# Delta rule: two buffers for the spread diagonal blocks, a residual tile, another order of work

## The diff under test

The diagonal blocks of even and odd steps go to ring[0] and ring[1]. Each read back is eight DMAs of 16 partitions. The residual has its own tile, in the part of ring[2] that held the decay rows of step 1. The Gram products, decay logs, lower matrices and diagonal blocks of step j+2 move forward within step j, and the exponentials of the decay rows are split off and come last on ScalarE. The load of the first half of the output weights (ring[1]) now comes after the diagonal blocks, that of the second half (ring[2]) after the last solve.

```diff
-        diag = ring[0][:, 0:BASE * P]
+        diag = [ring[i][:, 0:BASE * P] for i in range(2)]
+        residual = [half(ring[2], 1), half(ring[2], 6)]
...
@@ SyncE
-                ring_load(("out", l, 0))
-
...
-                    if j:
-                        need(dn_inv, j)
-                    src = bass.AP(tensor=diag_own, offset=(l * NCH + j) * P * P, ap=[[BASE * P, P // BASE], [0, BASE], [1, BASE * P]])
-                    sp.dma_start(diag, src).then_inc(diag_loaded.sem, 16)
+                    if j >= 2:
+                        need(dn_inv, j - 1)
+                    for b in range(P // BASE):
+                        src = bass.AP(tensor=diag_own, offset=((l * NCH + j) * P + BASE * b) * P, ap=[[0, BASE], [1, BASE * P]])
+                        sp.dma_start(diag[j % 2][BASE * b:BASE * b + BASE], src).then_inc(diag_loaded.sem, 16)
...
                 for j in range(1, NCH):
                     diag_load(j)
+                need(dn_inv, 4)
+                ring_load(("out", l, 0))
                 need(dn_dlog, 10)
                 need(dn_erow, 10)
+                need(dn_seq, 28)
                 ring_load(("out", l, 1))
...
@@ TensorE
-                            ins = mm(bank(3 * d + 2)[:, hcol(h)], B[d]["XT"][:, h, :], B[d]["CT"][j % 2][:, h, :],
-                                     start=True, stop=True)
+                            ins = mm(bank(3 * d + 2)[:, hcol(h)], B[d]["XT"][:, h, :], residual[d][:, h, :], start=True, stop=True)
...
                     level_x(j, 1)
+                    if j < 3:
+                        gram_kk(j + 2, 0)
                     last_w(j)
+                    if j < 3:
+                        gram_kk(j + 2, 1)
                     key_state(j)
                     last_x(j)
-                    if j < 3:
-                        gram_kk(j + 2, 0)
                     solve_u(j)
-                    if j < 3:
-                        gram_kk(j + 2, 1)
                     out_state(j)
...
@@ ScalarE
                 decay_exps(1)
+                row_exps(1)
+                diag_blocks(1)
                 inverse_spread(0)
-                diag_blocks(1)
                 for j in range(5):
+                    if j < 3:
+                        decay_exps(j + 2)
                     last_copies(j)
+                    if j < 3:
+                        diag_blocks(j + 2)
                     if j < 4:
                         inverse_spread(j + 1)
-                    if j < 3:
-                        decay_exps(j + 2)
                     out_copies(j)
                     if j < 3:
-                        diag_blocks(j + 2)
+                        row_exps(j + 2)
...
@@ VectorE
                     if j < 4:
                         query_mats(j + 1, 1)
+                    if j < 3:
+                        decay_logs(j + 2)
                     level_add(j, 1)
+                    if j < 3:
+                        lower_mats(j + 2, 0)
+                    if j == 0:
+                        need(dn_erow, 4)
...
-                            ins = V.scalar_tensor_tensor(B[d]["CT"][j % 2][:, h, :], bank(3 * d + 1)[:, h * P:(h + 1) * P],
+                            ins = V.scalar_tensor_tensor(residual[d][:, h, :], bank(3 * d + 1)[:, h * P:(h + 1) * P],
                                                          col(egc, d, cc, h), tok[:, 1, cc, h * P:(h + 1) * P], ALU.mult, ALU.add)
                         ins.then_inc(dn_res.sem, 1)
+                    if j < 3:
+                        lower_mats(j + 2, 1)
...
                     if j < 3:
-                        decay_logs(j + 2)
+                        diag_pick(j + 2)
                     if j < 4:
                         inverse_turn(j + 1)
...
-                    if j < 3:
-                        lower_mats(j + 2)
-                        diag_pick(j + 2)
...
@@ GpSimd, diag_inverse(j)
-                    need(diag_loaded, 16 * (j + 1))
+                    need(diag_loaded, P * (j + 1))
...
-                        row = both_ways(ring[0], P * n + n + 1, P * back + 64, BASE, left)
+                        row = both_ways(ring[j % 2], P * n + n + 1, P * back + 64, BASE, left)
```

More of the change, by code:

```diff
@@ L443, in build @@
         dn_rhs = signal("dn_rhs", 5)
-        diag_loaded = signal("diag_loaded", 80)
+        diag_loaded = signal("diag_loaded", NCH * P)
         dn_inv = signal("dn_inv", 5)
@@ L570, in diag_load @@
                     need(aux_stored, 16 * (j + 2))
-                    if j:
-                        need(dn_inv, j)
-                    src = bass.AP(tensor=diag_own, offset=(l * NCH + j) * P * P, ap=[[BASE * P, P // BASE], [0, BASE], [1, BASE * P]])
-                    sp.dma_start(diag, src).then_inc(diag_loaded.sem, 16)
+                    if j >= 2:
[3 more added lines that the diff above has]
+                        sp.dma_start(diag[j % 2][BASE * b:BASE * b + BASE], src).then_inc(diag_loaded.sem, 16)
                 slot_free(held_before[("out", l, 1)])
+                slot_free(held_before[("out", l, 0)])
                 need(aux_stored, 16)
@@ L1475, in decay_exps, with row_exps @@
                         A_(B[d]["DT"], B[d]["DT"], ACT.Exp).then_inc(dn_dexp.sem, 1)
+                def row_exps(j):
                     for d in range(2):
@@ L1539, in _ @@
                         decay_exps(0)
+                        row_exps(0)
                     if t == 7:
@@ L1880, in decay_logs, with lower_mats @@
                         ins.then_inc(dn_dlog.sem, 1)
[L1882 to L1890, removed]
+                def lower_mats(j, d):
+                    cc = chunk(j, d)
+                    need(dn_dexp, 2 * j + d + 1)
+                    need(dn_prep, 4 * j + d + 1)
+                    if j >= 2:
+                        need(dn_level, 12 * (j - 2) + 9 + d)
+                    for h in range(4):
+                        ins = V.scalar_tensor_tensor(B[d]["CT"][j % 2][:, h, :], pbank(j, d)[:, h * P:(h + 1) * P],
+                                                     beta[:, cc, 4 * d + h:4 * d + h + 1], B[d]["DT"][:, h, :], ALU.mult, ALU.mult)
+                    ins.then_inc(dn_mat.sem, 1)
                 def query_mats(j, d):
@@ L1953, in _ @@
                     if t == 5:
-                        lower_mats(0)
+                        for d in range(2):
+                            lower_mats(0, d)
                     if t == 7:
@@ L1960, in _ @@
                 decay_logs(1)
-                lower_mats(1)
+                for d in range(2):
+                    lower_mats(1, d)
                 diag_pick(1)
```

## The computation

```python
a_mat = jnp.where(strict, jnp.einsum('bhnid,bhnjd->bhnij', kb, k) * decay, 0.0)
rhs = jnp.concatenate([v * be[..., None], kb * jnp.exp(gc)[..., None]], axis=-1)
sol = lax.linalg.triangular_solve(a_mat + jnp.eye(DN_CHUNK, dtype=a_mat.dtype), rhs,
                                  left_side=True, lower=True, unit_diagonal=True)
u_base, w_dec = sol[..., :dv], sol[..., dv:]
a_qk = jnp.einsum('bhnid,bhnjd->bhnij', q, k) * decay
...
def step(s, inp):
    ub, wd, aqk, qd, kd, cd = inp
    u = ub - jnp.einsum('bhcd,bhde->bhce', wd, s)
    o = jnp.einsum('bhcd,bhde->bhce', qd, s) + jnp.einsum('bhij,bhje->bhie', aqk, u)
    s = s * cd[..., None, None] + jnp.einsum('bhcd,bhce->bhde', kd, u)
    return s, o
```

## Where the time went without the edit

| | |
|---|---|
| median of 3 runs | 1925.05 us (1922.97 to 1928.47) |
| profiled execution, its time | 1920.8 us |
| profiled execution, its span | 1919.0 us |
| PE busy | 1591.7 us (83%) |
| DVE busy | 773.9 us (40%) |
| ACT busy | 469.3 us (24%) |
| POOL busy | 278.5 us (15%) |
| diagonal blocks read back | 10 reads of 1024.0 KB |

### One profiled run, no edit

How to read it: one execution, slowest core, us unless ns; L and a number is a source line. 1 busy time by engine, 2 the same in 40 slices (tenths; PEclk the granted TensorE clock), 3 DMA queues, 4 the chain that set the end, 5 groups by cost and what they waited for, 6 DMA issues and landing times. The chain is left out here.

```text
span 1919.0 us, 22928 instructions
## 1 busy us (share of the span) xinstructions
PE 1591.7 (83%) x8725; PEld 1002.9 (52%) x8725; DVE 773.9 (40%) x1586; ACT 469.3 (24%) x884; POOL 278.5 (15%) x446
## 2 busy tenths in 40 slices
PE   6899997975776976999689999977477688599994
PEld 3455564544676544455355555653477644445453
DVE  2389223554553332111255861356355423311115
ACT  1211132352311222222141112335222121322121
POOL 0200211024422012000212000002353201200002
PEclk9999997977787987999889999987787899699996
DMA  9611899712131007999581201541212210799975
GB/s 343 144 53 44 252 307 359 283 56 48 26 61 56 31 23 286 369 366 362 213 228 44 88 23 55 206 151 45 58 25 46 53 51 33 274 393 355 371 281 186
DMA packets 120063, 318.79 MB, mean 166 GB/s; under 512 B 28388, under 2 KB 37926, under 8 KB 105638
## 3 DMA queue, kind: packets, MB, share of 16 engines
q1 hardware_dynamic: 72064, 237.63, 34.7%
q0 software_dynamic: 14080, 53.48, 8.1%
q10 hardware_dynamic: 33830, 26.45, 5.0%
HBM read 250.70 MB, written 67.78 MB: 166 GB/s over the span
## 5 line engine op out<-in xcount | busy, mean ns | idle before, releaser
L736 PE MATMUL ps<-hreg,ring 128*128 128x512 f32 x768 | 397.0, 599 | 11.1 <-ACT hreg L1330 11.1
L737 PEld LDWEIGHTS ps<-hreg,ring 128*128 128x128 f32 x768 | 147.1, 192 | 185.1 <-issue 185.1
L1163 PE MATMUL ps<-ring,tok 128*128 128x512 f32 x544 | 238.5, 597 | 0.2 <-issue 0.2
L1163 PEld LDWEIGHTS ps<-ring,tok 128*128 128x128 f32 x544 | 104.5, 192 | 130.7 <-issue 130.7
L737 PE MATMUL ps<-hreg,ring 128*128 128x128 f32 x768 | 148.3, 275 | 0.0
L1178 PE MATMUL ps<-ring,work 128*128 128x512 f32 x272 | 124.0, 600 | 0.0
L736 PEld LDWEIGHTS ps<-hreg,ring 128*128 128x128 f32 x768 | 117.6, 194 | 11.7 <-issue 11.7
L2174 DVE TENSOR_TENSOR work<-work,ps 128x256 f32<-128x256 f32 x34 | 14.2, 421 | 251.1 <-ACT work L1608 251.1
L1745 DVE SCALAR_TENSOR_TENSOR mixA<-cin_reg,small,mixA 128x655 f32<-128x655 f32 x120 | 107.1, 896 | 0.0
L2178 DVE COPY zs<-ps 128x1024 f32<-128x1024 f32 x34 | 41.6, 1225 | 122.5 <-PE ps L1178 122.5
L1759 DVE SCALAR_TENSOR_TENSOR tmp_reg<-mixb_reg,small,tmp_reg 128x642 f32<-128x642 f32 x96 | 84.7, 882 | 0.0
(11 more groups left out here) (353 smaller groups left out, 2679.2 us busy)
## 6 DMA issues: line engine op xcount, KB each, us to landing
ring<-in_w SPq DMA_DIRECT2D x102, 1024.0 KB, 8.2
ring<-in_w_mod SPq DMA_DIRECT2D x24, 2048.0 KB, 12.8
ring<-in_w_in SPq DMA_DIRECT2D x12, 2048.0 KB, 8.1
ys<-zs ACTq DMA_DIRECT2D x34, 512.0 KB, 7.8
tok<-xs SPq DMA_DIRECT2D x30, 512.0 KB, 10.7
xs<-zero POOLq DMA_DIRECT2D x8, 1792.0 KB, 19.6
ys<-zero POOLq DMA_DIRECT2D x8, 1664.0 KB, 20.2
ring<-diag_own SPq DMA_DIRECT2D x10, 1024.0 KB
```

The costliest lines, as they stand in the source:

```text
L736: mm(o[:, 0:TS], lhs(k), rhs(k)[:, 0:TS], start=k == 0, stop=k == nk - 1)
L737: ins = mm(o[:, TS:T], lhs(k), rhs(k)[:, TS:T], start=k == 0, stop=k == nk - 1)
L1163: ins = mm(bank(2 + q), xgT[q][:, k, :], w, start=k == 0, stop=k == KD - 1)
```

## Measured

Run time went down by 3.9%.

| | before | after |
|---|---|---|
| median | 1924.01 us (1921.78 to 1928.47, 4 runs) | 1849.36 us (1846.69 to 1853.84, 4 runs) |
| ratio to before | | 0.9612, 95% interval 0.9584 to 0.9639 |
| span of the profiled execution | 1919.0 us | 1845.6 us |
| PE busy | 1591.7 us (83%) | 1574.8 us (85%) |
| DVE / ACT / POOL busy | 773.9 / 469.3 / 278.5 us | 772.8 / 471.4 / 278.0 us |

The account below looks back on a forecast made before the run. Bound taken: the loop through the diagonal blocks. Four turns 31 us shorter, 4 us back for the last read, about 4.5 us before the first step: 27 to 31 us a layer, 27 counted, 54 in both; 1871 us, between 1856 and 1893.

Parts of the forecast that it names:

- the loop: Path through the diagonal blocks, spread to spread of the inverses, said to bound the kernel where the change acts.
- one turn: Spread, pick and store of the new block, read back, GpSimd's inverse: some 34 us before the change.
- the main chain of levels and solve: Levels, residual, solve, output of the delta rule's steps: expected to become the loop after the change.
- The output weights' later load: The output weights' second half, loaded after the last solve, should still come before its use.
- two buffers: With these and step j+2's early work, the read and the inverse of diagonal blocks get a whole step of slack.
- The four turns: Between the five spreads of a layer: 140.4 us before, some 109 us after, 31 us less.
- the first step: Picking block 1 before the first spread removes most of VectorE's 16.8 us wait, about 4.5 us of it before this step.
- steps with lookahead: Steps that also make step j+2's work: 28 us each, against 25 to 26 us for those without.
- The price of the decay logs: 3.09 us of decay logs between a level's mask and its sum, about 2.4 us of them exposed.
- 4 us a layer taken back for the last read: The last block's read still competes with the load of the output weights, so 4 us of the gain is lost.
- 27 us a layer: Gain counted per layer, from an estimate of 27 to 31 us; 54 us in both layers.
- The feared other side: A read's eight pieces go one after another, 11.05 us each: turn 88 us or more, kernel about 2,340 us; slower 0.03.

## Review

### Why the prediction was right in its direction and wrong in its size

**The main cause.** The kernel before chained each inverse of diagonal blocks to the one before it by VectorE's order: the pack of the next blocks stood behind the transposes that wait for the inverse in hand. The change packs them ahead of those transposes, so their store, read and inverse run beside the next step. With the new order of work kept and the storage put back to one buffer and one read, the kernel took 1864.0 us: 60 of the 74.7 us. With only the pack put back behind the transposes, and all else as changed, it took 1876.2 us: 26.9 us were gone, and the turns were again 30 to 31 us, spread to spread. In that run the copies and the lower matrices stayed early. What their places give no run separates, block 1's copy apart (below), nor what the residual's own tile and the later loads give. The parts do not add up: with the kernel before and the new storage alone 25.5 us were gained, as a shorter read is worth more while the loop is closed (8.2 and 10.3 us a stage there, 3.5 and 1.5 in the new order; the stage is a layer's stretch from the first read back to the loads of expert weights).

**Right: the loop, and that it would open.** The prediction took one turn (spread, pack, store, read, inverse) as the limit, about 34 us, and expected the main chain of levels and solve to take its place. Measured are turns of 26.5, 27.2, 26.6 and 22.2 us, and only one later spread of the first layer waits for its inverse, 2.4 us. The output weights' later load came in time, as forecast: no engine waits for it in the trace.

**Wrong: the credit to two buffers.** The prediction named the two buffers first among what gives the read and the inverse slack. With one buffer and eight pieces the stage took 157.1 and 157.5 us, against 157.0 and 157.7 us with two: the second buffer gave nothing there. Only the read of block 1 is issued before the inverse ahead of it ends (443.41 against 449.4 us), and that block has time to spare.

**The four turns: forecast at 109 us, 31 us less.** They take 102.5 us in the first layer and 105.6 in the second, against 138.7 before: 36.2 and 33.1 us less. (The 140.4 us of the prediction ran to the last of eight spread instructions, 1.7 us too far.) The first turn holds the gain of the first step, which the prediction set apart from the 109 us and then left out (see below): with the copy of block 1 put back behind the first spread the turns took 107.7 and 110.5 us, in the mean the 109 forecast. That they met it so closely is luck in part: this first turn took 31.3 and 31.5 us, and the other steps with lookahead 26.3 to 27.4, in place of 28 each. The prediction also did not count on a higher clock: in the stage TensorE's busy time fell from 129.0 to 123.4 us a layer at a granted clock of 0.89 for 0.79. How much of that shortened the turns is not shown. The price of the decay logs between a level's mask and its sum, put at 2.4 us, was sized about right: they took 2.2 to 3.5 us, and the gap between the level's products on TensorE grew from 0.4 us to between 2.0 and 3.4, by 1.6 to 3.0 us. (Gram products now fill 1.2 us of it, the rest is idle.)

**Wrong: 4 us a layer taken back for the last read.** The prediction let it compete with the output weights' load as before, when it took 14.8 us (563.82 to 578.61). In eight pieces it took 10.2 us with that load right behind it; with one DMA, in the changed order, it took 14.6. The prediction gave the pieces no worth at all. Nor would one DMA have cost 4 us: with it, in the changed order, the stage took only 3.5 and 1.5 us longer, and the first read alone, which nothing hides, made up 2.2 and 2.6 us of that. The slack that the prediction gave to the reads largely covered the last one too.

The Trainium skill, "DMA: Bandwidth & Descriptors", section "Why a DMA increments its semaphore by 16 and not by 1", says that a DMA runs on the largest number of engines, up to 16, that divides the outermost dimension of both sides (leaving out dimensions of size 1). By that page, as an estimate, the old read, whose source is 8 groups of 16 copies, had 8 engines, and each piece has 16. The trace agrees: the stretch of 12 us around the old read shows a DMA share of 0.37, that of 11 us around a new one 0.71. Yet a read alone became only about 1 us shorter (11.05 to 10.13 us).

**Wrong: the first step, seen and then not counted.** The prediction found 4.5 us ahead of the first level in VectorE's wait for block 1's copy, and then took 27 us a layer, which leaves them out. With that copy alone put back behind the first spread the kernel took 1859.6 us, 10.3 us more, 5.1 a layer.

So two terms of the sum failed: the 4 us taken back for the last read, which met no such delay, and the 4.5 us of the first step, which were left out and shorten the turns by 5 us. Less the 1.7 us by which the turns before were read too long, they make up the 7.4 us by which the stage's 34.8 and 34.0 us, in the mean, exceed the 27 forecast. (The first read is also 2 us shorter, but the stretch behind the last spread some 2 us longer, since that spread now comes while the step before is still in its output.) Twice 7.4 us is most of the 21 us by which the forecast gain of 54 us fell short; 4.6 us of the spans' difference lie outside the stage, which is within the scatter. The range ended at 1856 us, 7 us too high. The feared other side, pieces that go one after another, did not come: the first read's eight pieces were issued in 3.6 us, and GpSimd started on them 10.2 us after the first issue.

### What to carry to other kernels

When an engine that runs in order makes the input of a long side chain, look at which wait stands ahead of that instruction: here two small VectorE operations of 0.6 us behind the wrong wait cost 27 us. Before giving a second buffer the credit for overlap, read whether the next transfer was ever held by the first buffer. When a loop opens, count every wait that the rows show to be gone, that ahead of the first step too, and ask of each delay that is carried over whether the new slack covers it.

### What the runs showed of the hardware

The same step of the changed kernel took 24.2 us in layer 1 and 28.7 us in layer 2. Both stretches run from one copy of XT's last block to the next:

```profile
499.80:524.00 24.20, 22.21 (x323) 20.75 (x322) 17.85 (x54) 9.45 (x27) 10.45 (x21) 1.00 0.34 49
...
1378.40:1407.10 28.70, 25.36 (x324) 23.74 (x323) 19.74 (x56) 9.48 (x26) 16.49 (x44) 0.88 0.27 40
```

TensorE does the same work in both. Of the 4.5 us, 3.2 are its busy time, and 1.3 are idle time ahead of L962 (2.28 in place of 0.94 us). That idle time comes from VectorE: in the second stretch GpSimd's inverse starts beside the decay logs, and their eight operations take 3.52 us; in the first it starts behind them (517.48), and they take 2.18 us (515.25).

```profile
1393.91 3.52 DVE L1888 SCALAR_TENSOR_TENSOR hreg<-ring,small,cst 128x128 f32<-128x128 f32 x8
1394.01 0.40 POOL L2306 COPY dsm<-cst 128x128 f32<-128x128 f32 x1 [3.80 <-DMA ring<-diag_own]
```

So it is in all eight profiles: the eight operations took 2.18 to 2.21 us where the inverse ran beside at most 0.6 us of them, 2.43 us in one case of about 1 us, and 2.71 to 3.74 us where it ran beside 2 us or more. No run was made to isolate this. TensorE in the second stretch, where it slows:

```profile
1395.14 1.16 PE L916 MATMUL ps<-dnT 128*128 128x128 f32 x8
...
1398.58 0.67 PE L962 MATMUL ps<-work,hreg 64*64 64x64 f32 x8 [2.28 <-DVE ring L1939]
...
1400.83 2.07 PE L916 MATMUL ps<-dnT 128*128 128x128 f32 x8
```

After 2.28 us of idling behind VectorE the eight matmuls of the Gram products (L916) take 2.07 us in place of 1.16, at a granted clock of 0.50: the lower of the two levels, 1.2 GHz in place of 2.4. In the first stretch the idle time at that place is 0.94 us, and the granted clock stays at 1.00. The Trainium skill, "TensorE: Matmul & The Clock Gate", section "What's actually happening", says that the engine is throttled by default and that activity releases it; these two stretches agree. But the length of this one idle time does not decide the clock. In the changed kernel the engine kept the high level behind 2.07 us of idling, and in the changed kernel with its storage put back (one buffer, one DMA for a read) it fell to the low one behind 0.94 us. The first two lines are from the changed kernel, the last two from the other:

```profile
1373.01 0.68 PE L962 MATMUL ps<-work,hreg 64*64 64x64 f32 x8 [2.07 <-DVE ring L1939]
...
1374.82 1.16 PE L916 MATMUL ps<-dnT 128*128 128x128 f32 x8
...
498.34 0.68 PE L961 MATMUL ps<-work,hreg 64*64 64x64 f32 x8 [0.94 <-DVE ring L1938]
...
500.58 2.07 PE L915 MATMUL ps<-dnT 128*128 128x128 f32 x8
```

What decides which step falls stays open. It differs between the two layers of one run, and with it the stage: the changed kernel with the storage put back took 166.8 us at a clock of 0.84 in one layer and 159.2 at 0.89 in the other. So part of that run's 14.7 us may be the clock, not the storage.
